# A hybrid decoder layer on eight cores: the long convolution on eight phases of 16 channels instead of four of 32

## The chip, the cores and the metric

The kernel runs on the eight cores of one Trainium2 chip. Each core computes one of the eight prompt sequences (2048 positions) and 16 of the 128 sample rows; the cores exchange nothing. The metric is the device time in microseconds of the slowest core; before the change its median is 735.45 us over three runs (734.94 to 736.65).

## The reference

One layer with two parallel paths. Group A: a gated linear unit, a causal depthwise convolution of width 31, a layer norm over 1024 channels, SiLU and a SiLU gate. Group B: a depthwise convolution of width 4, an RG-LRU recurrence along the sequence, a SiLU gate. Both go through `w_out`, are added to the residual, a per-layer embedding is added, and a root mean square norm ends it.

```python
u = _rmsnorm(h, g_norm)
z = u @ w_in                      # a_val, a_glu, a_gate, b_x, b_gate
v = a_val * jax.nn.sigmoid(a_glu)
v, new_a = _causal_dwconv(v, buf_a, w_dw_a, b_dw_a)        # 31 taps
v = jax.nn.silu(_layernorm(v, ln_g, ln_b)) * jax.nn.silu(a_gate)
xb, new_b = _causal_dwconv(b_x, buf_b, w_conv_b, b_conv_b) # 4 taps
yb, h_last = _rglru(xb, h0, w_r, b_r, w_i, b_i, lam)
yb = yb * jax.nn.silu(b_gate)
h = h + jnp.concatenate([v, yb], axis=-1) @ w_out
h = h + (p @ w_pe) * jax.nn.sigmoid(h @ w_pg)
y = _rmsnorm(h, g_final)
```

## The kernel before

Data lie channels by positions: uT holds the normed x as 8 chunks of 128 channels by 2048 positions in bf16. The 2048 positions are four tiles of 512 (`nt`), and within a tile they are stored by phase, positions of equal remainder modulo 4 together.

**First stage.** SP loads x as 16 DMAs (`load_x`, `xtile`), one per tile and phase, 128 rows of 4 KB at a stride of four rows. ScalarE squares each (`square_x`), GpSimd takes the root (`root_x`), VectorE scales it (`pre_row`), TensorE transposes it (`turn_x`), VectorE writes it into uT (`uT_scale`). Slots 0 to 2 of the main loop already run while the rest is loaded: slot 1 needs loads 4 to 7, slot 2 needs 8 to 11, slot 3 needs 12 to 15.

**Main loop**, 32 slots `u` = (channel chunk u // 4, tile u % 4), written out by hand for each engine in program order. A slot has b_x (`bx`), the 4-tap convolution (`conv_b`), a_val and a_glu (`inproj`), a pass of the long convolution (`conv_a`, some slots two) with its statistics (`stats`), the gates' two matmuls (`gates`) and b_gate (`bg`). ScalarE copies b_x into bxb with a strided write (`bx_copy`), so that `conv_b` sees positions in their order; VectorE's `lru` runs b2, the scan, the state's copy and mixB's product, which reads the scan's result with a stride (`nat`). Weights come in 40 pieces, cast to bf16 by DMAs on GpSimd's queue into a ring of 8 (`cast`); the table `CAST_AT` says in which slot.

**The long convolution.** Values v of a chunk go to DRAM (`write_v`) and come back with 4 phases x 32 channels on the 128 partitions (`spread_v`, into vI). GpSimd builds the matrices T from the taps (`taps`); nine shifts of 512 columns are nine matmuls. A pass covers 32 channels; 32 passes. `taps(i + 2)` waits for pass i. The result goes through ScalarE (`conv_out`, stage), VectorE (`conv_half`: square and bf16 copy) and TensorE (`stats`: sums over channels per phase), and through DRAM (`gather_cv`, `fetch_cv`) back to channels on partitions in cvN.

**Between loop and last stage.** Mean and variance of each position are completed after slot 31 (`mean_i`, `m2_i`, `rstd_i`); `spread(r)` brings them to 128 partitions; then for n = 0 to 31 VectorE subtracts the mean (`center`), GpSimd scales (`rescale`), ScalarE takes SiLU (`silu_ln`), TensorE computes the gate (`gate`), VectorE multiplies (`gated`). TensorE has five PSUM banks in turn; a gate's bank comes free with `gated`. Recurrences 30 and 31 stand among the first centers.

**Last stage.** For 17 tiles of 128 rows: w_out (`mixed`), residual (`add_x`), transposes, w_pg and w_pe (`embed`), norm, store; `load_row` and `store_row` move the rows on SP's queue.

Of the kernel before, what the change touches and what calls it, by code (L numbers as in the profile page):

```python
# [105 lines left out]
def build_nc():  # L106
# [131 lines left out]
    over("free", [128, 2 * TN])  # L238
    rnat = [over(f"rnat{i}", [128, TN]) for i in range(2)]
    mean_i = over("mean_i", [128, TN])  # L240
    m2_i = over("m2_i", [128, TN])
    rstd_i = over("rstd_i", [128, TN])
    esel_sb = over("esel_sb", [128, 4, 128])
    mixA0 = over("mixA0", [128, TN], BF16)
    wr_sb = over("wr_sb", [128, 1024], BF16)
# [66 lines left out]
    def xtile(ap):  # L312
        return ap.rearrange("(n i r) d -> n r i d", n=NT, i=128, r=4)
# [26 lines left out]
    with ExitStack() as es:  # L340
# [1154 lines left out]
```

## Time and profile before

| | before |
|---|---|
| median of the runs | 735.45 us |
| profiled execution, its own time | 735.41 us |
| its span, slowest core (4) | 733.9 us |
| spans of the eight cores | 726.5 to 733.9 us |
| mean granted TensorE clock | 0.960 |
| TensorE busy | 645.9 us (88%) |
| VectorE busy | 447.7 us (61%) |
| ScalarE busy | 382.2 us (52%) |
| GpSimd busy | 240.9 us (33%) |
| DMA | 83.47 MB, mean 114 GB/s |
| packets under 2 KB | 31136 of 52284 |

All comes from one profiled execution. Matmuls are pipelined and their ends are modelled, so the distance between two starts says more than a duration; a few matmul records are missing. A share of the busy time is an average over stages with different limits. The DMA share is the mean busy share of the core's 16 DMA engines. Clock 1.0 is TensorE's upper level, 2.4 GHz, 0.5 the lower, 1.2 GHz.

### The profile page before, as it was taken

The page shows a single profiled execution, that of the slowest core. Times are in us where ns is not written, and L with a number is a line of the kernel's source. Part 1 is how long each engine was busy: PE and PEld are TensorE (multiplying, and loading weights), DVE is VectorE, ACT ScalarE, POOL GpSimd, SP SyncE. Part 2 cuts the span into 40 slices and gives each one's busy share as a digit, 9 for nine tenths or more (in the row PEclk, how much of TensorE's full clock was granted, in tenths as well). Part 3 has the DMA queues.
Part 4 walks back from the last instruction along what each step waited for, and adds up shares of the span by engine and source line. Part 5 has one row for each costly group of instructions (what it writes and reads, how often), then busy time and mean ns, then how long its engine had stood idle before and what let it go on. Part 6 is the DMA issues. An engine that isn't in the chain of part 4 may idle for free.

```text
span 733.9 us, 11551 instructions; the slowest of 8 cores (726.5 to 733.9 us)
## 1 busy us (share of the span) xinstructions
PE 645.9 (88%) x3326; PEld 296.6 (40%) x3384; DVE 447.7 (61%) x586; ACT 382.2 (52%) x555; POOL 240.9 (33%) x269
## 2 busy tenths in 40 slices
PE   7777499999999979999898883899999999999981
PEld 3333244444444434444343331344444444444430
DVE  3354725777786866787867887565335554644443
ACT  3455337664666556656766682566334354433431
POOL 3351225354354443453633414565151000000000
PEclk9899799999999999999999996999999999999996
DMA  8980024526547247364645573721752524222111
GB/s 190 205 214 0 1 79 80 122 58 115 157 91 161 83 77 190 65 162 105 150 87 161 117 197 100 211 72 59 181 185 80 175 87 116 87 62 86 62 58 61
DMA packets 52284, 83.47 MB, mean 114 GB/s; under 512 B 9760, under 2 KB 31136, under 8 KB 51504
## 3 DMA queue, kind: packets, MB, share of 16 engines
q1 hardware_dynamic: 42176, 62.95, 28.2%
q0 software_dynamic: 10048, 19.78, 17.0%
q8 instruction: 30, 0.49, 0.3%
q14 instruction: 30, 0.25, 0.1%
HBM read 81.10 MB, written 30.24 MB: 152 GB/s over the span
## 4 chain that ended last, share of the span: by engine, by line
PE 53%; DVE 16%; issue 11%; ACT 9%; DMA 6%; POOL 1%; DVEq 1%; ACTq 0%; POOLq 0%; SPq 0%
PE psg L448 16%; PE psg L538 16%; PE psg L561 8%; PE psg L513 6%; DVE xb L957 6%; DMA ring<-w_in 5%; DVE xb L951 2%; PE psg L572 2%; ACT th L693 2%; DVE mixB L965 2%; PE psg L472 2%; ACT L693 2%; DVE uT L901 2%; ACT bxb L679 1%; PE psg L481 1%
## 5 line engine op out<-in xcount | busy, mean ns | idle before, releaser
L448 PE MATMUL psg<-uT,ring 128*128 128x512 bf16 x999 | 243.2, 391 | 25.7 <-DMA ring<-w_in 11.4
L448 PEld LDWEIGHTS psg<-uT,ring 128*128 128x128 bf16 x1024 | 99.6, 100 | 152.3 <-issue 45.5
L1169 POOL TENSOR_TENSOR T<-maskb,w_sb 128x1152 bf16<-128x1152 bf16 x32 | 69.9, 2185 | 92.2 <-PE psg L481 90.9
L513 PE MATMUL psg<-uT,ring 128*128 128x512 bf16 x256 | 62.1, 399 | 15.3 <-DVE mixA L980 10.8
L1176 POOL TENSOR_TENSOR asq<-aa 128x512 f32<-128x512 f32 x32 | 35.7, 1116 | 121.0 <-ACT aa L717 121.0
L481 PE MATMUL psg<-vI,T 128*128 128x512 bf16 x281 | 66.6, 379 | 0.9 <-DVE th L943 0.5
L561 PE MATMUL psg<-wpg_sb,h1T 128*128 128x512 bf16 (+1 forms) x268 | 61.1, 379 | 2.6 <-ACT h1T L771 2.3
L538 PE MATMUL psg<-wo_sb,mixB 128*128 128x512 bf16 x252 | 60.3, 379 | 0.2
L756 ACT ACTIVATE h<-cvh 128x1024 bf16<-128x1024 f32 (+1 forms) x17 | 17.9, 1056 | 74.5 <-DVE cvh L987 74.5
L925 DVE SCALAR_TENSOR_TENSOR vch<-th,psg 128x512 bf16<-128x512 f32 x32 | 22.0, 686 | 56.9 <-ACT th L693 56.9
L538 PE MATMUL psg<-wo_sb,cvN 128*128 128x512 bf16 x232 | 55.8, 379 | 0.4
L1198 POOL TENSOR_SCALAR sq<-sq 128x2 f32<-128x2 f32 (+1 forms) x9 | 1.7, 191 | 163.9 <-ACT junkp L779 163.9
L957 DVE TENSOR_TENSOR_SCAN xb<-aa,hst,xb 128x512 f32<-128x512 f32 x24 | 50.0, 2083 | 5.8 <-DVE xb L951 5.8
L679 ACT ACTIVATE bxb<-psg 128x512 bf16<-128x512 f32 x32 | 42.3, 1322 | 20.9 <-PE psg L448 20.9
L1211 POOL TENSOR_TENSOR cvN<-cvN,rnat 128x512 f32<-128x512 f32 x32 | 40.8, 1285 | 36.1 <-DVE cvN L973 29.4
L996 DVE SCALAR_TENSOR_TENSOR thp<-thp,psg 128x512 f32<-128x512 f32 (+1 forms) x34 | 23.2, 683 | 45.9 <-PE psg L572 40.4
L932 DVE TENSOR_TENSOR sqh<-stage 128x512 bf16<-128x512 f32 x32 | 47.0, 1469 | 2.2 <-ACT stage L703 1.5
L513 PEld LDWEIGHTS psg<-uT,ring 128*128 128x128 bf16 x256 | 25.2, 102 | 49.7 <-issue 25.4
L481 PEld LDWEIGHTS psg<-vI,T 128*128 128x128 bf16 x288 | 27.5, 97 | 34.0 <-issue 3.0
L711 ACT ACTIVATE asq<-psg,der 128x512 f32<-128x512 f32 x32 | 21.9, 684 | 36.4 <-DVE xb L951 26.6
L987 DVE TENSOR_TENSOR cvh<-psg,cvh 128x512 f32<-128x512 f32 (+1 forms) x34 | 22.7, 686 | 28.8 <-PE psg L538 28.7
L561 PEld LDWEIGHTS psg<-wpg_sb,h1T 128*128 128x128 bf16 (+1 forms) x272 | 26.3, 97 | 34.4 <-issue 3.0
(171 smaller groups left out, 1014.8 us busy)
## 6 DMA issues: line engine op xcount, KB each, us to landing
ring<-w_in POOLq DMA_DIRECT2D x40, 256.0 KB, 6.8
xrow<-x_p SPq DMA_DIRECT2D x16, 512.0 KB, 11.7
cscr<-stage SPq DMA_DIRECT2D x32, 256.0 KB
cvN<-cscr SPq DMA_DIRECT2D x8, 1024.0 KB, 10.8
cvh<-x_p SPq DMA_DIRECT2D x16, 512.0 KB, 4.5
y_p<-cvh SPq DMA_DIRECT2D x16, 512.0 KB, 3.2
vscr<-vch SPq DMA_DIRECT2D x8, 512.0 KB, 2.6
vI<-vscr SPq DMA_DIRECT2D x32, 128.0 KB
```

Source lines behind the costliest of these rows:

```text
L448: i = pe.matmul(ps[:], lhsT=w[:, kc * 128:(kc + 1) * 128], rhs=uT[:, kc, nt * TN:(nt + 1) * TN], start=(kc == 0), stop=(kc == 7))
L481: i = pe.matmul(ps[:], lhsT=T[i_ % 2][:, dq, :], rhs=vI[:, g, dq:dq + TN], start=(dq == 0), stop=(dq == 8))
L513: i = pe.matmul(ps[:].rearrange("p (n q) -> p n q", q=128), lhsT=slot_of(32 + c)[:, kc * 128:(kc + 1) * 128], rhs=uT[:, kc, :].rearrange(" ...
L538: i = pe.matmul(ps[:R, :], lhsT=lhs, rhs=wo_sb[:, kc, hf * 512:(hf + 1) * 512], start=(kc == 0), stop=(kc == 15))
L561: i = pe.matmul(ps[:R, :], lhsT=h1T[s % 2][:, kc * 128:kc * 128 + R], rhs=wpg_sb[:, kc, hf * 512:(hf + 1) * 512], start=(kc == 0), stop=(k ...
L679: act.activation(out=nat(bxb[:, o:o + TN]), in_=rq(ps[:]), func=AF.Copy).then_inc(a_bx, 1)
L693: act.activation(out=th[k % 2][:], in_=bank_of[("ag", c, nt)][:], func=AF.Tanh, scale=0.5).then_inc(a_th, 1)
L932: dve.tensor_tensor(out=sq16[:], in0=stage[i_ % 2][:], in1=stage[i_ % 2][:], op=ALU.mult).then_inc(v_sq, 1)
L957: dve.tensor_tensor_scan(out=h[:], data0=aa[u % 2][:], data1=h[:], initial=hst[:, u - 1:u] if nt > 0 else 0.0, op0=ALU.mult, op1=ALU.add). ...
L1169: pool.tensor_tensor(out=T[i_ % 2][:].rearrange("p a (b c) -> p (a b) c", c=32), in0=maskb[:].unsqueeze(1).to_broadcast([128, 36, 32]), in ...
L1176: pool.tensor_tensor(out=a2[u % 2][:], in0=aa[u % 2][:], in1=aa[u % 2][:], op=ALU.mult).then_inc(p_a2, 1)
L1211: pool.tensor_tensor(out=cvN[:, n, :], in0=cvN[:, n, :], in1=rnat[n // 8 % 2][:], op=ALU.mult).then_inc(p_mul, 1)
```

## The change

The positions are stored in eight phases instead of four, everywhere: `rq`, `nat`, the row loads, stores and pT. A pass of the long convolution is now two halves of 16 channels with 8 phases on the partitions, each five shifts of 256 columns. Bias, statistics, T, the spread of v and the gathering of the result follow in halves. The taps w2 are loaded by chunk into two buffers. The mean, the variance and the reciprocal have 256 columns. Root and reciprocal come ahead of the last gate exponentials and of `b_first(31)`, and recurrences 30 and 31 go behind `gated(1)` and `gated(4)`. `CAST_AT` casts two pieces in slots 1 mod 4 instead of 3 mod 4.

```diff
-        while _u < 31 and (len(CAST_AT[_u]) >= (2 if _u % 4 == 3 or _u >= 28 else 0 if _u % 4 == 2 else 1) or any(CAST_AT[_u + 1:])):
+        while _u < 31 and (len(CAST_AT[_u]) >= (2 if _u % 4 == 1 or _u >= 28 else 0 if _u % 4 == 2 else 1) or any(CAST_AT[_u + 1:])):
...
+HN = TN // 2
+NP = 8
+NQ = SEQ // NP
+TQ = TN // NP
+DQ = 5
...
-        return ap.rearrange("p (q r) -> p r q", r=4)
+        return ap.rearrange("p (q r) -> p r q", r=NP)
...
-    def xtile(ap):
-        return ap.rearrange("(n i r) d -> n r i d", n=NT, i=128, r=4)
+    def xblock(ap, nt, r):
+        return ap.rearrange("(n i r) d -> n r i d", n=NT, i=TQ, r=NP)[nt, 2 * r:2 * r + 2]
...
-                for dq in range(9):
-                    i = pe.matmul(ps[:], lhsT=T[i_ % 2][:, dq, :], rhs=vI[:, g, dq:dq + TN], start=(dq == 0), stop=(dq == 8))
+                for h in range(2):
+                    for dq in range(DQ):
+                        i = pe.matmul(ps[:, h * HN:(h + 1) * HN], lhsT=T[i_ % 2][:, h, dq, :], rhs=vI[:, g, h, dq:dq + NQ],
+                                      start=(dq == 0), stop=(dq == DQ - 1))
...
+                    act.wait_ge(v_var, 1)
+                    act.activation(out=m2_i[:], in_=m2_i[:], func=AF.Sqrt, bias=EPS).then_inc(a_std, 1)
                 if BG_FIRST[u]:
                     gate_exp(u)
...
-            lru(NU - 2)
-            center(0)
-            center(1)
-            lru(NU - 1)
-            center(2)
-            center(3)
...
+            for n in range(NU + 4):
                 if n < NU:
                     center(n)
-                gated(n - 4)
+                if n >= 4:
+                    gated(n - 4)
+                if n == 5:
+                    lru(NU - 2)
+                if n == 8:
+                    lru(NU - 1)
...
-                pool.tensor_tensor(out=T[i_ % 2][:].rearrange("p a (b c) -> p (a b) c", c=32),
-                                   in0=maskb[:].unsqueeze(1).to_broadcast([128, 36, 32]),
+                n = 2 * DQ * NP
+                pool.tensor_tensor(out=T[i_ % 2][:].rearrange("p h a (b c) -> p (h a b) c", c=16),
+                                   in0=maskb[:].unsqueeze(1).to_broadcast([128, n, 16]),
...
+                if g == 3 and c + 2 < 8:
+                    pool.wait_ge(p_T, i_ + 1)
+                    load_w2(c + 2)
...
-                    sp.dma_start(out=xrow[4 * t + r][:], in_=xtile(x_p)[t, r]).then_inc(d_x[4 * t + r], 16)
+                    sp.dma_start(out=xrow[4 * t + r][:], in_=xblock(x_p, t, r)).then_inc(d_x[4 * t + r], 16)
...
-                sp.dma_start(out=vI[:, g, 8:8 + TN], in_=vscr[c][32 * g:32 * g + 32].rearrange("p r q -> r p q")).then_inc(d_vI[g], 16)
+                for h in range(2):
+                    o = 32 * g + 16 * h
+                    sp.dma_start(out=vI[:, g, h, 4:4 + NQ], in_=vscr[c][o:o + 16].rearrange("p r q -> r p q")).then_inc(d_vI[g], 16)
...
-                src = xtile(x_p)[s % 4, s // 4] if s < 16 else x_s[:, :]
-                sp.dma_start(out=row(s)[:R], in_=h2v(src)).then_inc(d_row[b], 16)
+                if s < 16:
+                    for k in range(2):
+                        sp.dma_start(out=row(s)[TQ * k:TQ * (k + 1)], in_=h2v(xblock(x_p, s % 4, s // 4)[k])).then_inc(d_row[b], 16)
```

On SP's queue, from the last loads of x to the first passes: xrow is a tile of x, vch and vscr are v on its way to DRAM, vI is v by phases, cscr the result in DRAM; the shape is the destination's. Before:

```order
L1296 DMA xrow_114<-x_p 128x1024
L1296 DMA xrow_115<-x_p 128x1024
L1301 DMA vscr<-vch_73 128x2048
L1301 DMA vscr<-vch_74 128x2048
L1310 DMA vI<-vscr 128x1x512 x4
L1316 DMA cscr<-stage_68 4x32x512
L1310 DMA vI<-vscr 128x1x512
```

And now:

```order
L1327 DMA xrow_115<-x_p 128x1x1024
L1327 DMA xrow_116<-x_p 128x1x1024
L1332 DMA vscr<-vch_73 128x2048
L1332 DMA vscr<-vch_74 128x2048
L1343 DMA vI<-vscr 128x1x256 x8
L1351 DMA cscr<-stage_68 8x16x256 x2
L1343 DMA vI<-vscr 128x1x256 x2
```

The loads of x keep their number and place; their destination now carries a third dimension of 1, as vI's always did, because the source has three. The spreads and gatherings are twice as many and half as long.

On VectorE, from slot 31 to the first gated products: xb is the recurrence (its three rows end with mixB's product), cvN the centered convolution, mixA a gated product. Before:

```order
L938 SCALAR_TENSOR_TENSOR thi_61<-thi_61,xb_55 128x512
L1072 RECIPROCAL rstd_i<-m_i 128x512
L951 SCALAR_TENSOR_TENSOR xb_54<-thi_60,asq_58 128x512
L957 SCALAR_TENSOR_TENSOR xb_54<-aa_62,hst,xb_54 128x512
L960 COPY hst<-xb_54 128x1
L965 SCALAR_TENSOR_TENSOR mixB<-xb_54,thg_64 128x512
L973 TENSOR_TENSOR cvN<-cvN,pss 128x512 x2
L951 SCALAR_TENSOR_TENSOR xb_55<-thi_61,asq_59 128x512
```

And now:

```order
L1088 RECIPROCAL rstd_i<-m_i 128x256
L956 SCALAR_TENSOR_TENSOR thi_61<-thi_61,xb_55 128x512
L991 TENSOR_TENSOR cvN<-cvN,pss 128x512 x5
L999 TENSOR_TENSOR mixA_137<-psg,cvN 128x512
L991 TENSOR_TENSOR cvN<-cvN,pss 128x512
L999 TENSOR_TENSOR mixA_138<-psg,cvN 128x512
L969 SCALAR_TENSOR_TENSOR xb_54<-thi_60,asq_58 128x512
L975 SCALAR_TENSOR_TENSOR xb_54<-aa_62,hst,xb_54 128x512
L978 COPY hst<-xb_54 128x1
L983 SCALAR_TENSOR_TENSOR mixB<-xb_54,thg_64 128x512
```

Five centers and two gated products now come ahead of recurrence 30.

On TensorE one pass in the loop, between a piece of a_glu and the gates: T is the matrices of the taps, pss the statistics. Before:

```order
L448 MATMUL psg<-uT,ring_46 128x512 x8
L481 MATMUL psg<-vI,T_76 128x512 x9
L486 MATMUL pss<-cvh,blkb 128x512
L487 MATMUL pss<-sqh,blkb 128x512
L494 MATMUL psg<-xbh,wri_82 128x512
```

And now:

```order
L458 MATMUL psg<-uT,ring_46 128x512 x8
L492 MATMUL psg<-vI,T_76 128x256 x10
L500 MATMUL pss<-cvh,blkb 128x256 x2
L500 MATMUL pss<-sqh,blkb 128x256 x2
L509 MATMUL psg<-xbh,wri_83 128x512
```

The pass stays where it was in the slot.

## Rows read from the trace of the kernel before

**Rows 1.** Stages: window, length, PE, PEld, DVE, ACT, POOL busy (instructions), clock, DMA share, GB/s

```profile
2.00:52.00 50.00, 38.16 (x192) 17.45 (x196) 20.30 (x27) 21.93 (x37) 20.12 (x42) 0.90 0.95 222
52.00:89.00 37.00, 23.39 (x147) 11.46 (x147) 23.56 (x30) 19.11 (x32) 7.04 (x15) 0.89 0.02 2
110.00:398.00 288.00, 269.00 (x1364) 122.19 (x1392) 214.04 (x253) 181.54 (x252) 129.72 (x119) 0.99 0.50 114
454.00:517.00 63.00, 58.52 (x300) 26.13 (x300) 34.74 (x55) 36.44 (x58) 36.59 (x31) 0.96 0.43 123
```

**Rows 2.** DMA issues: count, KB each, median us to landing where known

```profile
ring<-w_in POOLq DMA_DIRECT2D x40, 256.0 KB, 6.8
xrow<-x_p SPq DMA_DIRECT2D x16, 512.0 KB, 11.7
...
vI<-vscr SPq DMA_DIRECT2D x32, 128.0 KB
```

**Rows 3.** Windows of 1 us, columns as Rows 1: spreads of v alone; full engines

```profile
110.00:111.00 1.00, 0.50 (x3) 0.30 (x4) 0.53 (x2) 1.00 (x3) 0.00 (x0) 1.00 0.27 97
...
436.00:437.00 1.00, 1.00 (x7) 0.42 (x5) 0.94 (x1) 0.99 (x2) 0.94 (x2) 1.00 1.06 414
```

**Rows 4.** Timeline, first stage: start, us, engine, line, operation, [idle before <-releaser]

```profile
75.27 1.05 ACT L662 ACTIVATE junk<-xrow 128x1024 bf16<-128x1024 f32 x1
...
89.15 3.57 PE L448 MATMUL psg<-uT,ring 128*128 128x512 bf16 x8 [1.25 <-DVE uT L901]
```

**Rows 5.** Timeline, one convolution pass, taps and scan beside it; a scan without taps

```profile
224.61 2.11 PE L481 MATMUL psg<-vI,T 128*128 128x512 bf16 x9
226.56 0.38 PE L486 MATMUL pss<-cvh,blkb 128*128 128x512 bf16 x1
...
226.88 2.11 POOL L1169 TENSOR_TENSOR T<-maskb,w_sb 128x1152 bf16<-128x1152 bf16 x1 [2.93 <-PE psg L481]
...
227.23 2.84 DVE L957 TENSOR_TENSOR_SCAN xb<-aa,hst,xb 128x512 f32<-128x512 f32 x1 [0.24 <-DVE xb L951]
...
264.08 1.28 DVE L957 TENSOR_TENSOR_SCAN xb<-aa,hst,xb 128x512 f32<-128x512 f32 x1 [0.24 <-DVE xb L951]
```

**Rows 6.** Chain of waits that ended last, slots 12 to 15: start, us, what

```profile
199.55 0.61 ACT th L693
...
209.40 4.83 DMA ring<-w_in
...
224.93 0.61 ACT th L693
...
239.23 0.81 PE psg L448 x3
```

**Rows 7.** Timeline, TensorE, last stage: eight transposes and what follows

```profile
542.31 0.61 PE L550 MATMUL pss<-identb,h 128*128 128x128 bf16 x8
542.75 0.59 PE L538 MATMUL psg<-wo_sb,mixA 128*128 128x512 bf16 x2
```

**Rows 8.** Groups by line: busy us, mean ns, idle before; strided (L679, L965) and not

```profile
L679 ACT ACTIVATE bxb<-psg 128x512 bf16<-128x512 f32 x32 | 42.3, 1322 | 20.9 <-PE psg L448 20.9
...
L965 DVE SCALAR_TENSOR_TENSOR mixB<-xb,thg 128x512 bf16<-128x512 f32 x30 | 32.7, 1090 | 0.4 <-issue 0.3
...
L943 DVE SCALAR_TENSOR_TENSOR thg<-thg,psg 128x512 f32<-128x512 f32 x30 | 20.4, 679 | 2.9 <-ACT thg L728 2.9
...
L693 ACT ACTIVATE th<-psg 128x512 f32<-128x512 f32 x32 | 19.1, 597 | 28.5 <-PE psg L448 28.3
```

**Rows 9.** Timeline between loop and gates: recurrence 30, centers, first gated product, gate 4

```profile
440.48 0.63 DVE L951 SCALAR_TENSOR_TENSOR xb<-thi,asq 128x512 f32<-128x512 f32 x1
...
443.82 1.27 DVE L973 TENSOR_TENSOR cvN<-cvN,pss 128x512 f32<-128x512 f32 x2
...
453.07 0.68 DVE L980 TENSOR_TENSOR mixA<-psg,cvN 128x512 bf16<-128x512 f32 x1
...
453.89 6.36 PE L513 MATMUL psg<-uT,ring 128*128 128x512 bf16 x16 [10.85 <-DVE mixA L980]
```

More of the change, by code:

```diff
@@ L237, in build_nc @@
     o_s = o2[0]
-    over("free", [128, 2 * TN])
     rnat = [over(f"rnat{i}", [128, TN]) for i in range(2)]
[L240 to L243, printed above, removed]
+    mean_i = over("mean_i", [128, NQ])
+    m2_i = over("m2_i", [128, NQ])
+    rstd_i = over("rstd_i", [128, NQ])
+    esel_sb = over("esel_sb", [128, NP, 128])
+    over("gap", [128, 768])
     mixA0 = over("mixA0", [128, TN], BF16)
+    mixA1 = over("mixA1", [128, TN], BF16)
     wr_sb = over("wr_sb", [128, 1024], BF16)
@@ L503, in spread @@
                     pe.wait_ge(v_sub, 8 * (r - 1))
-                pe.matmul(psS[r % 2][:], lhsT=esel_sb[:, r, :], rhs=mean_i[:], start=True, stop=True)
                 ps = bank(("es", r))
-                pe.matmul(ps[:], lhsT=esel_sb[:, r, :], rhs=rstd_i[:], start=True, stop=True).then_inc(e_es, 1)
+                for t_, b_ in ((mean_i, psS[r % 2]), (rstd_i, ps)):
+                    for h in range(2):
+                        i = pe.matmul(b_[:, h * HN:(h + 1) * HN], lhsT=esel_sb[:, 2 * r + h, :], rhs=t_[:], start=True, stop=True)
+                i.then_inc(e_es, 1)
             def gate(n):
@@ L699, in conv_out @@
                 if i_ >= 2:
-                    act.wait_ge(d_ret[i_ % 2], 16 * (i_ // 2))
+                    act.wait_ge(d_ret[i_ % 2], 32 * (i_ // 2))
                     act.wait_ge(v_cv16, i_ - 1)
                     act.wait_ge(v_sq, i_ - 1)
-                act.activation(out=stage[i_ % 2][:], in_=bank_of[("cv", i_)][:], func=AF.Identity, scale=0.5,
-                               bias=bdwi_sb[:, i_:i_ + 1]).then_inc(a_cv, 1)
+                for h in range(2):
+                    i = act.activation(out=stage[i_ % 2][:, h * HN:(h + 1) * HN], in_=bank_of[("cv", i_)][:, h * HN:(h + 1) * HN],
+                                       func=AF.Identity, scale=0.5, bias=bdwi_sb[:, 2 * i_ + h:2 * i_ + h + 1])
+                i.then_inc(a_cv, 1)
             def gate_exp(u):
@@ L1064, in _ @@
                     dve.wait_ge(a_msq, 1)
[L1065 removed]
+                    dve.tensor_tensor(out=m2_i[:], in0=psS[1][:, 0:NQ], in1=m2_i[:], op=ALU.subtract).then_inc(v_var, 1)
                     lru(NU - 3)
+                    dve.wait_ge(a_std, 1)
+                    dve.reciprocal(out=rstd_i[:], in_=m2_i[:]).then_inc(v_rln, 1)
                 if BG_FIRST[u]:
@@ L1315, in gather_cv @@
                 sp.wait_ge(a_cv, i_ + 1)
-                sp.dma_start(out=cscr[c][32 * g:32 * g + 32].rearrange("p r q -> r p q"), in_=stage[i_ % 2][:]).then_inc(d_ret[i_ % 2], 16)
+                for h in range(2):
+                    o = 32 * g + 16 * h
+                    sp.dma_start(out=cscr[c][o:o + 16].rearrange("p r q -> r p q"), in_=stage[i_ % 2][:, h * HN:(h + 1) * HN]).then_inc(d_ret[i_ % 2], 16)
             def fetch_cv(c):
-                sp.wait_ge(d_ret[0], 32 * (c + 1))
-                sp.wait_ge(d_ret[1], 32 * (c + 1))
+                sp.wait_ge(d_ret[0], 64 * (c + 1))
+                sp.wait_ge(d_ret[1], 64 * (c + 1))
                 if c == 0:
@@ L1338, in store_row @@
                 sp.wait_ge(v_y, s + 1)
-                dst = xtile(y_p)[s % 4, s // 4] if s < 16 else y_s[:, :]
-                sp.dma_start(out=h2v(dst), in_=row(s)[:R]).then_inc(d_row[s % NROW], 16)
+                if s < 16:
+                    for k in range(2):
+                        sp.dma_start(out=h2v(xblock(y_p, s % 4, s // 4)[k]), in_=row(s)[TQ * k:TQ * (k + 1)]).then_inc(d_row[s % NROW], 16)
+                else:
+                    sp.dma_start(out=h2v(y_s[:, :]), in_=row(s)[:R]).then_inc(d_row[s % NROW], 16)
             sp.dma_start(out=vecs_sb[:].rearrange("p a b -> p (a b)"), in_=vecs).then_inc(d_vecs, 16)
```

124 lines of the change are left out of this document (65 added, 59 removed).

## The prediction

> **What bounds the kernel now.** I read the busy time by stage first. From 110 to 398 us (slots 4 to 28 of the main loop) TensorE is busy 269 of 288 us, VectorE 214, ScalarE 182, GpSimd 130: a loop near TensorE's pace. Between the loop and the gates TensorE idles 10.85 us in one piece [rows 9], and the gates (454 to 517) take 63 us of which 58.5 are busy [rows 1]. In the first stage (2 to 52 us) the DMA engines are full, 0.95 of sixteen; from 52 to 89 they are nearly idle, 0.02, and work that has piled up is done [rows 1].
>
> Next the DMA issues: x comes in 16 loads of 512 KB, all through SP's queue, median 11.7 us to landing; the spreads of v come as 128 KB each [rows 2]. Then windows of one microsecond, to see how many engines a transfer has. While nothing but spreads of v moves, the share is 0.27 of sixteen engines at 97 GB/s; with a transfer on all of them it is 1.06 at 414 GB/s [rows 3].
>
> Last, the chain of waits, for what sits between two stretches of TensorE work in the loop [rows 6].
>
> **The load of x (the largest term).** Before, each load of 512 KB has 128 rows at one stride on both sides. Now the source is `[nt, 2r:2r+2]` of "n r i d": 2 x 64 x 1024, a stride of one row outside and of eight inside, which cannot be one dimension; the destination keeps 128 partitions. Nothing splits it, while the loads and stores of the last stage are cut into two DMAs of 64 rows each. The trace of before has just such a pair: a spread of v goes from 4 x 32 x 512 to 128 partitions, and it runs at 0.27 x 16 = 4.3, so four engines, 97 / 4 = 24.3 GB/s each [rows 3]. The outermost count of the smaller side sets the number of engines. With an outermost 2 the x load gets two.
>
> The Trainium skill states it as a rule, in "DMA: Bandwidth & Descriptors", "Why a DMA increments its semaphore by 16 and not by 1": the number of engines is the largest up to 16 that divides the size of the slowest dimension of both sides. By that rule 128 and 4 give four, and the trace agrees (0.27 of sixteen); 128 and 2 give two. By the rule the sum is the one below, without it 719 us (first rival).
>
> Price: 16 x 512 KB = 8.39 MB. Per engine 24.3 GB/s (97 / 4) to 25.9 (414 / 16) [rows 3], so two move 48.5 to 51.8 GB/s: 173 to 162 us. The first eight weight pieces of 256 KB written (twice that read) [rows 2] are cast over all sixteen engines in the same stretch: 2.1 to 4.2 MB / 16 is 131 to 262 KB on each, 5 to 11 us more on the two. With the start at 1.5 us the last tile lands at 168 to 186. I take 174, since packets of a 4 KB row should reach the upper rate. Before, tile 15 was squared at 75.3, and the third slot's end hung behind it: squares, the sample row's root, its scaling, recurrence 0, tanh, two scalings into uT, then TensorE's bx(3) at 89.15 [rows 4]. That is 13.9 us; some of it was backlog that will be gone, so 12 (11 to 14). Slot 3 then starts at 174 + 12 = 186 in place of 89.15: **+97 us** (+90 to +111). Nothing hides it: slot 3 needs tiles 12 to 15, and 52 to 89 is all the slack there was. Queued behind the x loads on SP are only v's first write and spreads, which need slot 3 anyway.
>
> **The convolution.** A pass is now 10 matmuls of 256 columns for 9 of 512. Nine take 226.56 - 224.61 = 1.95 us [rows 5], 0.217 each. Is a weight load hidden behind 256 columns? Eight transposes of 128 columns, each with its own load, take 542.75 - 542.31 = 0.44, 0.055 each [rows 7], so even 128 columns cover it, and 256 cost 0.107: 1.07 a pass, 0.88 saved, 32 x 0.88 = 28 us if TensorE alone set the pace. (If load and columns added up: 0.16, 1.62 a pass, 11 us.)
>
> It doesn't set it alone. In a group of four slots the chain leaves TensorE twice: from the tanh at 199.55 to the weight piece that lands at 214.2, and from 224.93 to TensorE's next piece at 239.23 [rows 6]. Each of the two holds about two passes that TensorE runs beside it, whose saving only lengthens a wait. Only the pass after 214 is on the chain: 0.88. But the end of a pass releases GpSimd's taps (226.88, 2.11 us), and the scan beside them takes 2.84 in place of 1.28 [rows 5]: it ends after the taps do. Taps that start 0.88 sooner and take 1280 / 1152 as long (+0.23) let the scan end 0.65 sooner, in both chains. 0.88 + 2 x 0.65 = 2.2 a group, 7 groups: 15 us. ScalarE's output of a pass in two halves adds a fixed cost, about 0.2 us a slot, beside the chain mostly; I take 2 off. **-13 us** (-28 to +8).
>
> The +8 is the price of strides. The copy into bxb writes bf16 at a step of 4 elements and takes 1322 ns where a tanh of the same size takes 597; mixB's product reads f32 at a step of 4, 1090 where an unstrided one takes 679 [rows 8]. Steps become 8. From nothing to once more the difference: 0.73 + 0.41 = 1.14 in one chain a group, x 7 = 8. I take nothing, by the same rows: each access has left its neighbour already.
>
> The Trainium skill, "SBUF — State Buffer", "Door 1: The DMA port swizzle (why [64,N] ≈ [32,N])", has lines of 16 bytes, within which a stride is free: 4 f32, 8 bf16. The trace disagrees at a step of 4, where 679 became 1090 [rows 8]; by that rule a step of 8 f32 (32 bytes) is what begins to cost, 0.41 x 7 = 3 us more, and the measured row decides.
>
> The weight pieces' casts move from double at slots 3 mod 4 to double at 1 mod 4. The piece that TensorE waited for at 209.40 (4.83) [rows 6] is still cast in the same slot, behind the same instructions, with one transfer less at its back; TensorE comes 0.88 or more sooner, so the wait stays. w2 in eight small loads costs GpSimd one issue per group, under its idle time. The spreads get eight engines and half the bytes each: sooner, and not on the chain.
>
> **Between loop and gates.** Gate 4 needs the bank that gated(0) frees. Before, recurrence 30 ran from 440.48 to 443.82, then center(0) and (1), then recurrence 31, and gated(0) came at 453.07; TensorE idled 10.85 and started at 453.89, at half speed: 16 matmuls in 6.36 us where 3.41 would do [rows 9]. Now five centers (5 x 0.64 = 3.2 us) stand ahead of gated(0). Center(0) waits for the spread alone, so it comes 0 to 3.3 us sooner; root and reciprocal, sooner and on 256 columns, gain within that and not beside it. I take 1.2: 442.6 + 3.2 + 0.7 = 446.5, gate 4 at 446.8 with its wait, -7.1. The recurrences then stand after gated(1) and gated(4): 3.3 us each, 6.7, and about 1.1 for the scaled states, where VectorE's 0.64 + 0.68 a gate leave 1.71 - 1.32 = 0.4 to spare. By the order of banks (gate n needs gated(n - 4)) TensorE waits about 2.7 us at gate 6 and 3.6 at gate 9, 6.3. The slow stretch cost 2.9; part of it will go, part come back at those waits; I take 2.2 off. **-3 us** (-9 to +3). Behind the last recurrence on SP are the loads of wo, now some 8 us later, still 40 us ahead of their use.
>
> **Sum.** Against the profiled execution (735.41, span 733.9; the median of the runs is 735.45): 735.4 + 97 - 13 - 3 = **816 us**. Its own range: 735.4 + 90 - 28 - 9 = 788 to 735.4 + 111 + 8 + 3 = 857.
>
> **Rivals.**
> 1. The x load spreads over sixteen engines all the same, for instance because the destination's 128 decides. For it: the profile has no transfer with an outermost 2. Against it: the same pair of shapes with a 4 ran on four engines. Then 735.4 - 13 - 3 = 719 us, faster. It decides from eight engines up: 8.39 MB at 8 x 24.3 GB/s is 43 us, done by the 52 us of before. Chance 0.12.
> 2. Two engines, and the loop slows too: GpSimd's taps cost by the run (80 runs of 16 in place of 36 of 32), 2.11 x 80 / 36 = 4.7 us. Against it: nothing in the rows shows a price per run. The scan then ends 4.7 - 2.11 - 0.88 = 1.7 later in both chains; less the pass, 2 x 1.7 - 0.88 = 2.5 a group, 18 us, with the strides 26 in place of -13: 855 us. Chance 0.06.
> 3. The forecast, 0.82.
>
> A change within 0.2% (1.5 us) could not be told from none. Only rival 1 is faster: 0.12, with 0.01 within 0.2% and 0.87 slower. The range leaves out rival 1 and the top end: 786 to 850.
>
> **What would show it.** Right: from about 10 to 170 us a DMA share of 0.12 to 0.2 and some 50 GB/s; ScalarE's squares waiting for x about 10 us a tile; bx(3) near 186; then loop slots about 0.5 us shorter, scans still stretched, 256-column matmuls 0.107 apart; gate 4 some 15 us after gate 0, two waits after it; the last stage as before, 217 us. Wrong: a full DMA share in the first 50 us and tile 15 landed by 60 (rival 1); taps above 3 us (rival 2); a bx copy of 1.6 us or more (the strides).

## The result: 859.75 us, 1.168 times the time before, 44 us above the forecast

The changed kernel takes 859.75 us (median; lowest 858.51) against 735.45 before: a ratio of 1.168 (95% interval 1.164 to 1.173). The forecast was 816 with a range of 786 to 850. The direction was right, the size was not. Some executions were disturbed and count in no comparison: from the experiments on, a time is the median of the undisturbed ones (so 727.7 us where the texts put on record take 728.7), and for two kernels that left a single one, given without a ratio.

Where the 124 us went, by the three stretches of the prediction, read on the slowest core of each trace:

| stretch | before | after | change | forecast |
|---|---|---|---|---|
| start to bx(3) | 89.15 | 195.68 | +106.5 | +97 |
| bx(3) to the last gates(31) of the loop | 342.3 | 362.7 | +20.5 | -13 |
| gates(31) to the end of the span | 302.5 | 299.7 | -2.8 | -3 |

(gates(31) starts at 431.40 before and at 558.41 after.) The first and third lines are near their terms. The middle one misses by 33.5 us.

The stages of the changed kernel, columns as in [rows 1]:

```profile
52.00:89.00 37.00, 17.54 (x76) 7.89 (x76) 6.46 (x9) 9.09 (x13) 6.73 (x14) 0.68 0.28 69
120.00:150.00 30.00, 8.04 (x42) 4.52 (x42) 8.68 (x12) 6.70 (x13) 2.19 (x6) 0.56 0.13 53
180.00:196.00 16.00, 3.56 (x27) 2.19 (x28) 11.35 (x15) 5.11 (x9) 1.91 (x4) 0.50 0.01 4
196.00:559.00 363.00, 307.67 (x1759) 154.94 (x1758) 252.91 (x299) 250.09 (x329) 157.87 (x142) 0.94 0.49 110
```

From 120 to 150 us almost nothing but x moves: 0.13 x 16 = 2.1 engines, 53 GB/s. Before, 0.95 of sixteen were busy in the first stage [rows 1]. In the last line TensorE is busy 308 of 363 us; the same stretch of before, 343 us, had 317. TensorE does less and waits more, and its granted clock over the stretch is 0.94 where it was 0.98.

The squares of x, the last work ahead of slot 3, and the groups of the page that answer to [rows 8] and to the taps of [rows 5] (busy us, mean ns of one, idle before and its releaser):

```profile
L679 ACT ACTIVATE junk<-xrow 128x1024 bf16<-128x1024 f32 x16 | 17.2, 1074 | 112.4 <-DMA xrow<-x_p 112.4
L696 ACT ACTIVATE bxb<-psg 128x512 bf16<-128x512 f32 x32 | 78.1, 2458 | 26.0 <-PE psg L458 26.0
L1192 POOL TENSOR_TENSOR T<-maskb,w_sb 128x1280 bf16<-128x1280 bf16 x32 | 76.5, 2392 | 77.3 <-PE psg L492 77.2
L931 DVE CAST xbh<-xb 128x512 bf16<-128x512 f32 x32 | 27.5, 859 | 61.8 <-ACT xb L703 61.8
L509 PE MATMUL psg<-xbh,wri 128*128 128x512 bf16 x32 | 13.4, 418 | 47.3 <-DVE xbh L931 40.2
```

ScalarE waited 112 us for x. The copy into bxb takes 2458 ns where it took 1322 [rows 8]: this is the mark ("1.6 us or more") that the prediction named as fatal to its stride price. T costs 2392 ns, far from the 4.7 us of the second rival. And the matmuls of the gates wait 40.2 us for VectorE's cast of xb; before, such waits were 6.4 us in 3.

One such place in the timeline of the changed kernel (start, us, engine, line, operation, idle before it):

```profile
269.51 2.43 ACT L696 ACTIVATE bxb<-psg 128x512 bf16<-128x512 f32 x1
270.36 1.26 PE L492 MATMUL psg<-vI,T 128*128 128x256 bf16 x10 [0.97 <-DVE thg L961]
271.44 0.92 ACT L703 ACTIVATE xb<-psg,vecs_sb 128x512 f32<-128x512 f32 x1
271.84 2.33 POOL L1192 TENSOR_TENSOR T<-maskb,w_sb 128x1280 bf16<-128x1280 bf16 x1 [1.00 <-PE psg L492]
272.53 1.92 DVE L931 CAST xbh<-xb 128x512 bf16<-128x512 f32 x1 [2.32 <-ACT xb L703]
...
274.92 0.38 PE L509 MATMUL psg<-xbh,wri 128*128 128x512 bf16 x1 [2.86 <-DVE xbh L931]
```

Read it downwards. The copy of bx ends late, so xb ends late. The convolution, now short, ends early and releases GpSimd's T. So the cast of xb, which alone takes 0.43 us, falls beside T and takes 1.92. The gates' matmuls wait 2.86 us for it; in 15 slots they wait for this cast, 40.2 us in all.

Some of these waits cost more than their length. The next one of the same trace, and the first two groups of sixteen matmuls behind it:

```profile
300.16 0.38 PE L509 MATMUL psg<-xbh,wri 128*128 128x512 bf16 x1 [2.86 <-DVE xbh L931]
301.32 5.18 PE L458 MATMUL psg<-uT,ring 128*128 128x512 bf16 x16 [0.57 <-DVE vch L943]
307.20 3.62 PE L458 MATMUL psg<-uT,ring 128*128 128x512 bf16 x16
```

Sixteen matmuls that take 3.62 us at the upper clock level take 5.18 behind the two waits: the granted clock is 0.50 from 302 to 304 us, and 1.00 again from 305 on. The wait at 274.92 had no such tail.

### The profile page after: what moved, and what is told of

It is laid out like the page before. It is cut to its first block, busy times and chain, and to the rows that moved or that the text cites. A ratio compares the mean times of both kernels' runs of the same rounds, so it can differ in the third digit from the quotient of the medians.

```text
span 858.1 us, 12008 instructions; the slowest of 8 cores (853.2 to 858.1 us)
## 1 busy us (share of the span) xinstructions
PE 649.9 (76%) x3496; PEld 317.0 (37%) x3496; DVE 449.3 (52%) x586; ACT 425.6 (50%) x589; POOL 251.4 (29%) x276
## 4 chain that ended last, share of the span: by engine, by line
PE 50%; SPq 17%; DVE 10%; ACT 9%; issue 7%; DMA 5%; POOL 1%; DVEq 0%; ACTq 0%; POOLq 0%
PE psg L458 16%; SPq L1327 15%; PE psg L555 14%; PE psg L578 6%; PE psg L530 5%; DMA xrow<-x_p 4%; DVE xb L969 3%; PE psg L492 2%; DVE xb L975 2%; PE psg L482 2%; ACT bxb L696 2%; PE psg L589 2%; SPq L1385 2%; ACT xb L703 1%; DVE xbh L931 1%
## 5 line engine op out<-in xcount | busy, mean ns | idle before, releaser
L458 PE MATMUL psg<-uT,ring 128*128 128x512 bf16 x1024 | 262.8, 411 | 12.4 <-DVE uT L919 6.4
L458 PEld LDWEIGHTS psg<-uT,ring 128*128 128x128 bf16 x1024 | 104.0, 104 | 152.5 <-issue 59.4
L1192 POOL TENSOR_TENSOR T<-maskb,w_sb 128x1280 bf16<-128x1280 bf16 x32 | 76.5, 2392 | 77.3 <-PE psg L492 77.2
L436 PE MATMUL psg<-identb,xn 128*128 128x128 bf16 x128 | 15.1, 302 | 103.2 <-DVE xn L910 103.2
L696 ACT ACTIVATE bxb<-psg 128x512 bf16<-128x512 f32 x32 | 78.1, 2458 | 26.0 <-PE psg L458 26.0
L943 DVE SCALAR_TENSOR_TENSOR vch<-th,psg 128x512 bf16<-128x512 f32 x32 | 21.9, 686 | 101.8 <-ACT th L710 101.7
L679 ACT ACTIVATE junk<-xrow 128x1024 bf16<-128x1024 f32 x16 | 17.2, 1074 | 112.4 <-DMA xrow<-x_p 112.4
L530 PE MATMUL psg<-uT,ring 128*128 128x512 bf16 x256 | 59.8, 388 | 12.3 <-DVE cvN L999 6.6
L931 DVE CAST xbh<-xb 128x512 bf16<-128x512 f32 x32 | 27.5, 859 | 61.8 <-ACT xb L703 61.8
L436 PEld LDWEIGHTS psg<-identb,xn 128*128 128x128 bf16 x128 | 12.4, 138 | 107.9 <-issue 107.9
L509 PE MATMUL psg<-xbh,wri 128*128 128x512 bf16 x32 | 13.4, 418 | 47.3 <-DVE xbh L931 40.2
L1217 POOL TENSOR_SCALAR ssq<-ssq 128x1 f32<-128x1 f32 (+1 forms) x17 | 3.4, 201 | 145.5 <-ACT junk L679 144.9
```

The source lines that it names most:

```text
L436: i = pe.transpose(out=b16(ps)[:, kc * 128:(kc + 1) * 128], in_=xn16[k % 8][:, kc * 128:(kc + 1) * 128], identity=identb[:])
L458: i = pe.matmul(ps[:], lhsT=w[:, kc * 128:(kc + 1) * 128], rhs=uT[:, kc, nt * TN:(nt + 1) * TN], start=(kc == 0), stop=(kc == 7))
L530: i = pe.matmul(ps[:].rearrange("p (n q) -> p n q", q=128), lhsT=slot_of(32 + c)[:, kc * 128:(kc + 1) * 128], rhs=uT[:, kc, :].rearrange(" ...
L696: act.activation(out=nat(bxb[:, o:o + TN]), in_=rq(ps[:]), func=AF.Copy).then_inc(a_bx, 1)
L931: dve.tensor_copy(out=xb16[:], in_=xb[u % 3][:]).then_inc(v_xb16, 1)
L1192: pool.tensor_tensor(out=T[i_ % 2][:].rearrange("p h a (b c) -> p (h a b) c", c=16), in0=maskb[:].unsqueeze(1).to_broadcast([128, n, 16]), ...
```

## The experiments

**The load of x.** First the changed kernel with one edit: each tile of x comes in two transfers of 64 rows.

```diff
-sp.dma_start(out=xrow[4 * t + r][:], in_=xblock(x_p, t, r)).then_inc(d_x[4 * t + r], 16)
+for k in range(2):
+    sp.dma_start(out=xrow[4 * t + r][TQ * k:TQ * (k + 1)], in_=xblock(x_p, t, r)[k]).then_inc(d_x[4 * t + r], 16)
```

> The changed kernel, with each tile of x loaded in two transfers of 64 rows (one phase each) instead of one transfer whose source is 2 x 64 x 1024. Theory A (the source's outer size of 2 leaves the load two DMA engines of sixteen, and that alone delays the first main slot): the engines' busy share at the start goes back from 0.13 to about 0.7, the product bx(3) starts at 89 to 92 us as before the change instead of 195.7, and the time is 859.8 - 106.5 = 753 us (747 to 759). Rival B (the order of the rows in HBM, or SyncE's longer list of descriptors, is what slows the load): the load stays slow, bx(3) after 180 us, the time above 840 us. Rival C (the late start also costs clock later in the loop, the 20.5 us that the loop lost are partly its doing): bx(3) at 90, but the loop from bx(3) to the last gates under 352 us instead of 362.7, and the time 733 to 745 us.

Measured: 756.8 us, ratio to before 1.028 (1.025 to 1.031). bx(3) in its timeline, and TensorE's longest wait in its loop (us, times, longest):

```profile
91.06 3.57 PE L458 MATMUL psg<-uT,ring 128*128 128x512 bf16 x8 [1.25 <-DVE uT L919]
```

```profile
PE psg L509 <- DVE xbh L931: 40.1, 15, 2.9
```

bx(3) starts at 91.06, and the last gates at 454.8: the loop takes 363.7 us, as in the changed kernel, so the late start costs the loop nothing later; rivals B and C fall. The shape of the transfer is worth 103 us, the loop keeps its +21.

Then the opposite: the kernel before, with only the source of x reshaped to an outer size of 2, 4 and 8.

```diff
-in_=xtile(x_p)[t, r]
+in_=x_p.rearrange("(n i r) d -> n r i d", n=NT, i=64, r=8)[t, 2 * r:2 * r + 2]
```

> The kernel before the change, with the load of each tile of x taken from a source of shape 2 x 64 x 1024 (the shape that the change gives it) and nothing else changed; rows therefore go to other partitions than the rest of the kernel takes them for, and the output is of a permuted sequence. Theory A (that shape alone leaves two DMA engines): DMA share 0.13 while x loads, bx(3) at 190 to 198 us, time 735.5 + 106 = 842 us (835 to 848). Rival B (the delay comes from other parts of the change): time within 5 us of 735.

> The kernel before the change, with the load of each tile of x taken from a source of shape 4 x 32 x 1024; rows go to other partitions, so the output is of a permuted sequence. Theory A (the number of engines follows the source's outer size): four engines, share about 0.25 and 105 GB/s while x loads; 8.39 MB then take 80 us instead of 158, so the last tile lands near 95 instead of 174 us and bx(3) starts at 105 to 120; time 750 to 766 us. Rival I (only a size below some bound is split badly; four get sixteen engines): bx(3) at 89, 735 us. Rival J (four get two as well): 842 us.

> The kernel before the change, with the load of each tile of x taken from a source of shape 8 x 16 x 1024; rows go to other partitions, so the output is of a permuted sequence. With e5_before_x2 (0.13 of the engines, 53 GB/s, bx(3) at 197.8) and e8_before_x4 (bx(3) at 117.9) it is the third point. Theory A (as many engines as the source's outer size): eight engines could carry 210 GB/s, 8.39 MB in 40 us beside the weights; the load is then no longer what bx(3) waits for, which starts at 89 to 93; 735 to 739 us. Rival P (each halving of the engines costs the same): 745 us or more.

| outer size of the source | time | ratio to before | bx(3) |
|---|---|---|---|
| 128 (before) | 735.45 | 1 | 89.15 |
| 8 | 740.0 | 1.005 (1.002 to 1.008) | 99.84 |
| 4 | 764.7 | 1.040 (1.037 to 1.043) | 117.93 |
| 2 | 841.8 | 1.143 (1.139 to 1.147) | 197.80 |

The rows of outer size 2, from 120 to 150 us, and of outer sizes 4 and 8, from 2 to 52:

```profile
120.00:150.00 30.00, 7.14 (x40) 4.38 (x40) 6.61 (x10) 5.48 (x10) 2.20 (x6) 0.56 0.13 53
```

```profile
2.00:52.00 50.00, 30.99 (x144) 14.29 (x144) 10.93 (x17) 13.54 (x23) 10.44 (x25) 0.76 0.45 115
```

```profile
2.00:52.00 50.00, 31.14 (x160) 15.07 (x162) 17.79 (x25) 17.32 (x29) 17.05 (x37) 0.82 0.69 153
```

The share rises with the outer size: 0.13 alone for two, and with the weights beside x 0.45 and 0.69 where 128 rows gave 0.95 [rows 1]. Theory A holds at 2 and 4. At 8 it expected bx(3) at 89 to 93 and got 99.84, with a time some 4 us over before: by the theory, eight engines are nearly enough, not quite.

**The copy of bx.** On top of the split load, the copy out of PSUM was written in one run of 512 (values of other positions), then put in the order of the positions with the stride on the PSUM side (same values as the reference asks).

```diff
-act.activation(out=nat(bxb[:, o:o + TN]), in_=rq(ps[:]), func=AF.Copy)
+act.activation(out=bxb[:, o:o + TN].rearrange("p (q r) -> p q r", r=8),
+               in_=ps[:].rearrange("p (r q) -> p q r", r=8), func=AF.Copy)
```

> As e1_split, and ScalarE's copy of the bx product out of PSUM writes its 512 columns in one contiguous run (the reordering of the phases into positions is left out, so the values are those of other positions). It shows what the strided write costs the loop. Theory A (the copy at a write step of 8 bf16 elements, 2.46 us instead of 1.32, is what turned the loop's expected gain into a loss): the copy takes 0.6 us, 1.86 us less, the wait of the gates' matmuls for VectorE's cast of xb shrinks from 2.9 us to under 1.5, and the time is 25 to 45 us below e1_split, so 708 to 728 us if that is at 753. Rival D (the loop is slower for its 256-column matmuls, the doubled conv_out, or the casts and the second root that now lie under GpSimd's taps): the time is within 8 us of e1_split.

> As e1_split, but the copy of bx goes in the order of the positions: it reads PSUM at a step of 64 float32 (256 bytes) and writes bf16 contiguously; same values as the changed kernel. The cost of such a read is in no trace so far; its bounds are the plain copy (0.6 us) and the copy with the strided write (2.46 us). Theory A (only the small-element write with a stride is dear on ScalarE): 0.6 to 1.0 us a copy, time within 6 us of e2_split_plain, some 715 to 730 us, which would be below both kernels. Rival E (ScalarE pays for either side's stride, as the float32 read of PSUM too leaves a line with each element): 1.5 to 2.5 us a copy, time 740 to 755 us.

Measured: 729.0 us with the plain copy (ratio 0.990, 0.987 to 0.993) and 727.7 with the strided read (0.989, 0.986 to 0.992), 28 and 29 us below the split load alone: rivals D and E fall. Of the second, the instructions on the tile bxb (ns min/median/max, first and last start), the last gates in the timeline, and TensorE's longest waits in the loop:

```profile
L696 ACT ACTIVATE bxb<-psg x32: 578/596/609, 26.6 to 415.4; 128x512 bf16<-128x512 f32 x32
```

```profile
424.14 0.58 PE L509 MATMUL psg<-xbh,wri 128*128 128x512 bf16 x1 [2.63 <-DVE xbh L931]
```

```profile
PE psg L458 <- DMA ring<-w_in: 11.4, 5, 3.4
PE psg L458 <- DVE vch L943: 8.5, 7, 1.4
PE psg L509 <- DVE xbh L931: 7.4, 4, 2.9
```

Reading PSUM at a step of 256 bytes costs nothing that shows (596 ns for 597 of the unstrided tanh), writing bf16 at a step of 16 bytes quadruples the operation (2458). With the stride moved to the other side the wait for the cast falls from 40 to 7.4 us. This version computes all the reference asks for and is faster than both kernels; against the one before by 1.1%. I had 715 to 730 for it.

Part of these 29 us is the clock. The loop of the split load with the write step of 8, then with the strided read (columns as in [rows 1]), and TensorE's matmuls on uT in each:

```profile
91.00:455.00 364.00, 309.72 (x1757) 155.56 (x1758) 252.45 (x299) 250.56 (x328) 158.02 (x142) 0.94 0.50 110
89.00:424.00 335.00, 295.92 (x1756) 152.69 (x1756) 244.26 (x299) 202.06 (x329) 158.29 (x142) 0.97 0.54 118
```

```profile
L458 PE MATMUL psg<-uT,ring 128*128 128x512 bf16 x880 | 220.9, 404 | 6.6 <-DVE vch L943 2.4 <-DVE thg L961 1.6 <-DVE uT L919 1.3
L458 PE MATMUL psg<-uT,ring 128*128 128x512 bf16 x880 | 208.7, 387 | 22.7 <-DMA ring<-w_in 11.4 <-DVE vch L943 8.5 <-DVE thg L961 1.6
```

The same 880 matmuls take 12.2 us less where TensorE waits less for the cast and has the higher clock.

Is the step by itself the price? The kernel before was run with a write step of 8, and with the stride on the PSUM side.

```diff
-act.activation(out=nat(bxb[:, o:o + TN]), in_=rq(ps[:]), func=AF.Copy)
+act.activation(out=bxb[:, o:o + TN].rearrange("p (q r) -> p r q", r=8), in_=ps[:].rearrange("p (r q) -> p r q", r=8), func=AF.Copy)
```

> The kernel before the change, with the copy of bx written at a step of 8 bf16 instead of 4 (the PSUM bank read as eight rows of 64); nothing else changed, and the positions inside a tile of bx are mixed, so the output is that of other positions. Theory A (the step of the write alone sets the price): the copy takes 2.45 us instead of 1.32, and the loop grows. Each microsecond of the copy's busy time moved the loop by 28.9 / 59.5 = 0.49 in the changed kernel; 36.2 us more busy time give 18 us, so 753 us (747 to 762). Rival H (the copy is dear in the changed kernel for another reason, such as GpSimd's or VectorE's traffic beside it): 1.3 to 1.5 us a copy, 735 to 738 us.

> The kernel before the change, with only ScalarE's copy of bx put in the order of the positions (PSUM read at a step of 128 float32, bf16 written contiguously; same values). The copy should go from 1.32 to about 0.60 us, as the step of 64 float32 did in the changed kernel (2.45 to 0.60). Theory A (the copy's 1.86 us gave 28.9 us of loop in the changed kernel because gates' matmuls waited 40 us for the cast behind it; before the change that wait is 6.4 us in 3): the 0.73 us a copy give 3 to 10 us, so 726 to 733 us. Rival F (all of the copy is on the path in every second slot as in the changed kernel, 28.9 / 59.5 of the 23.3 us of copies saved): 11 us, about 724 us, which would leave nothing to the rest of the change. Rival G (the bound is the weights' DMA ring, 10.7 us in 5 waits): under 2 us, 734 to 736.

Measured: 747.2 us at step 8 (ratio 1.017, 1.014 to 1.019), 733.6 with the strided read (0.997, 0.995 to 0.999). The groups of ScalarE at step 8:

```profile
L679 ACT ACTIVATE bxb<-psg 128x512 bf16<-128x512 f32 x32 | 78.3, 2455 | 22.9 <-PE psg L448 22.9
L686 ACT ACTIVATE xb<-psg,vecs_sb 128x512 f32<-128x512 f32 x32 | 28.6, 892 | 1.1 <-DVE mixB L965 0.5 <-PE psg L472 0.5
```

2455 ns in a kernel where nothing else is new: the step alone sets it, and rival H falls. The next instruction is longer too, 892 ns instead of 692. The time at step 8 lies on the low edge of what I expected. The second run ends just above theory A's range, and nearer to rival G: where the copy is not late, taking its stride away gives 2 us.

**What is left.** Next the changed kernel as the prediction had priced it: x on sixteen engines, write step 4.

```diff
-act.activation(out=nat(bxb[:, o:o + TN]), in_=rq(ps[:]), func=AF.Copy)
+act.activation(out=bxb[:, o:o + TN].rearrange("p (q r) -> p r q", r=4), in_=ps[:].rearrange("p (r q) -> p r q", r=4), func=AF.Copy)
```

> As e1_split, but the copy of bx is written at a step of 4 bf16, as before the change (1.32 us; the positions inside a tile are mixed, so the values are those of other positions). It is the changed kernel as the prediction priced it: stride at nothing, x on sixteen engines. The prediction's own terms give 735 - 13 - 3 = 719. Theory A with what the runs showed since (e1_split 756.9 at 2.45 us, e3_split_pos 728.7 at 0.60 us; 28.9 us of loop for 59.5 us of copies, and before the change 12 us for 36.2, 2 us for 23.3: the first tenths count little and the later ones more): 732 to 738 us, gates' wait for the cast of xb 10 to 20 us in the loop; so the prediction's -13 was too large even at its own price of the copy. Rival M (the -13 was right and the stride took all the rest): 719 to 724 us.

> e11_split_w4 once more, for an interval (it had one undisturbed time, 743.8 us): the changed kernel with x on sixteen engines and the copy of bx at the old step of 4 (positions inside a tile mixed). Theory A: 741 to 746 us, so 5 to 10 us above the kernel before, and the prediction's -13 for the loop was some 20 us too large even without the dearer copy. Rival T (that run was disturbed): 732 to 738 us.

The first had a single time, 743.8 us, above the 732 to 738 expected. The repeat gave 743.2, ratio 1.013 (1.007 to 1.018). The prediction's own terms would be 719. So the dearer copy costs 756.8 - 743.2 = 13.6 us by the times, and these spread: the repeat's go from 740.0 to 747.4. By the traces it is more. bx(3) starts at 90.30 in the repeat, and the last gates here:

```profile
436.62 0.48 PE L509 MATMUL psg<-xbh,wri 128*128 128x512 bf16 x1 [2.55 <-DVE xbh L931]
```

The loop takes 346.3 us: 16.4 less than in the changed kernel, 4.0 more than before, where I had 13 less. So 17 to 20 us of the miss in the loop are not the stride. Two pieces of the chain of waits, of before and then of the repeat (start, us, what):

```profile
248.15 0.06 DVE vch L925
...
248.76 0.69 DVE xb L951
...
249.68 2.82 DVE xb L957
```

```profile
240.22 2.34 DVE xbh L931
...
255.32 0.06 DVE vch L943
...
255.93 2.61 DVE xb L969
...
258.76 1.30 DVE xb L975
```

Before, T lay beside the scan: 0.69 + 2.82 = 3.51 us for product and scan together. Now it lies beside the product ahead of the scan: 2.61 + 1.30 = 3.91. T that starts sooner did not free the chain; it moved on to the neighbour. And in other slots it meets the cast of xb, 2.34 us for 0.43. It does not stretch everything: vch, which reads one of its operands from PSUM, keeps its 0.69 us beside T in all twelve slots where they meet. The whole loop, of before and then of the repeat (products, and scans that carry a state over):

```profile
L951 DVE SCALAR_TENSOR_TENSOR xb<-thi,asq 128x512 f32<-128x512 f32 x28 | 26.1, 931 | 0.0
L957 DVE TENSOR_TENSOR_SCAN xb<-aa,hst,xb 128x512 f32<-128x512 f32 x21 | 45.5, 2165 | 5.1 <-DVE xb L951 5.1
```

```profile
L969 DVE SCALAR_TENSOR_TENSOR xb<-thi,asq 128x512 f32<-128x512 f32 x28 | 42.6, 1520 | 0.0
L975 DVE TENSOR_TENSOR_SCAN xb<-aa,hst,xb 128x512 f32<-128x512 f32 x21 | 28.7, 1367 | 5.1 <-DVE xb L969 5.1
```

Together 71.6 us before and 71.3 after: what left the scan came back in the product. The clock has a share as well: 0.95 in this loop for 0.98, and the matmuls on uT take 211.3 us for 856, where before 858 took 206.0.

Is that meeting the cost? GpSimd was made to wait for the cast before it builds T, with the copy at step 8 and with the strided read.

```diff
 for i_ in EARLY_AT[u]:
     if i_ + 2 < NU:
+        pool.wait_ge(v_xb16, u + 1)
         taps(i_ + 2)
```

> e1_split (756.9 us, write step 8), with one more wait: GpSimd's first construction of T in a slot waits until VectorE's cast of xb of that slot is done, so that the two no longer run side by side. Theory Q (the cast of 1.9 us beside T, against 0.43 us alone, is a good part of what the gates wait for; its mean of 860 ns goes back to 430): the wait of the gates' matmuls goes from 40.1 us in 15 down by 15 x 1.5 us, the loop is 10 to 20 us shorter, 738 to 748 us. Rival R (T then comes late and the convolution waits for it): the waits go over to the convolution's matmuls, time within 3 us of e1_split or above. Rival S (the cast is not on the path): no change.

> e3_split_pos (728.7 us, copy of bx in the order of positions), with the same wait of GpSimd for the cast of xb. There the cast takes 538 ns on average, so the collision is rare. Theory Q: 0 to 4 us faster, 724 to 729 us. Rival R (T late): 2 to 8 us slower.

Measured: 758.1 us (1.031, 1.027 to 1.035) and 727.4 (0.992, 0.988 to 0.996). Neither is faster than its base. Waits of TensorE in the first:

```profile
PE psg L509 <- DVE xbh L931: 21.9, 12, 2.7
PE psg L458 <- DVE vch L943: 12.7, 11, 1.4
```

The cast is back at 427 ns and its wait nearly halved from 40.1 to 21.9, as theory Q said. The time isn't: 10 us of waits turned up behind vch, and the loop, from 92.88 to 454.61, takes 361.7 us for the 363.7 of its base. Theory Q, which had the time at 738 to 748, had the mechanism of the cast and not its worth. Which of the meetings with T holds the loop, whether it is ScalarE's longer work (its output of the passes alone grew from 21.9 to 26.8 us by the halves), and how much of it is the clock, these runs don't settle.

**The order.** On the version with the strided read, two parts of the change were taken back singly: the last recurrences ahead of the gated products with the root after the loop, and the old slots of GpSimd's casts.

```diff
-                if n == 5:
-                    lru(NU - 2)
-                if n == 8:
-                    lru(NU - 1)
+            lru(NU - 2)
+            center(0)
+            center(1)
+            lru(NU - 1)
```

```diff
-        while _u < 31 and (len(CAST_AT[_u]) >= (2 if _u % 4 == 1 or _u >= 28 else ...
+        while _u < 31 and (len(CAST_AT[_u]) >= (2 if _u % 4 == 3 or _u >= 28 else ...
```

> e3_split_pos (728.7 us), with the order between the loop and the gated products put back to that of before: the last two recurrences ahead of the products, the root and reciprocal of the variance after the last conv_out and the loop. It prices that part of the change by itself. Theory A (what the prediction gave it: gate 4 came 22.1 us after gate 0 before and 14.6 us after the change, but later waits take back most): 3 us slower than e3_split_pos, 731 to 733 us. Rival K (the recurrences ahead of the products were the bound of that stretch): 7 us slower, 736. Rival L (nothing is left of it): within 1 us.

> e3_split_pos (728.7 us), with the rule that spreads GpSimd's casts of weights over the slots put back to that of before (two casts in the fourth slot of each group instead of in the second). Theory A (where the casts lie is worth little: the ring waits are 11.4 us in 5 with it and were 10.7 before): within 3 us of e3_split_pos. Rival N (the new places are what keeps the ring supplied): 5 to 12 us slower, with ring waits of 15 us or more. Rival O (VectorE's cast of xb under GpSimd's taps is lighter by the old places): 3 to 6 us faster.

The old order of the tail gave 725.8 us (0.987, 0.985 to 0.989), where I expected 3 us more than with the new one: it is 2 less, and the intervals of the two overlap (0.986 to 0.992 for the new). The wait moved as forecast, but in vain. TensorE at gate 4 in the new order and then in the old, on the version with the strided read:

```profile
439.19 5.94 PE L530 MATMUL psg<-uT,ring 128*128 128x512 bf16 x16 [4.50 <-DVE mixA L999]
446.97 1.10 PE L522 MATMUL pss<-mean_i,esel_sb 128*128 128x256 f32 x4 [1.84 <-DVE cvN L999]
...
458.42 11.73 PE L530 MATMUL psg<-uT,ring 128*128 128x512 bf16 x40 [2.92 <-DVE cvN L999]
```

```profile
442.66 6.46 PE L530 MATMUL psg<-uT,ring 128*128 128x512 bf16 x16 [10.27 <-DVE mixA L1000]
448.95 1.03 PE L522 MATMUL pss<-mean_i,esel_sb 128*128 128x256 f32 x4
```

One wait of 10.27 became 4.50 + 1.84 + 2.92 = 9.26, the 1.0 left being less than these runs can tell. From the last gates to the end it is 302.7 us in the new order's trace, 301.8 in the old one's and 302.5 before. The old places of the casts left a single time, 728.1 us; it speaks for theory A (little or nothing), but is inconclusive.

## Why the prediction missed

- **Two engines for x: right; the term 9.5 us too small.** +106.5 for +97, inside its +90 to +111. The share (0.13 for 0.12 to 0.2) and rate (53 for 48.5 to 51.8 GB/s) came as forecast. At 53 GB/s 8.39 MB take 158 us, but the last tile was squared at 181.8: the loads began at 1.5 us, and the rest, some 22 us, went while weights moved on the same engines, where I had 5 to 11. With x alone the squares come 10.0 us apart, beside the weights twice 13.7 and 14.4. From the last square to bx(3) it took 13.9 us, as before, and not 12.
- **Strides priced at nothing: wrong.** "Each access has left its neighbour already" was argued from the step of 4 and is false for the copy. It grew by 1.14 us, beyond even my upper bound of 0.73, and cost 13.6 us by the times, 16.4 by the loops of the two traces. For mixB's float32 read the same sentence was right: 1103 ns for 1090.
- **-13 for the convolution: wrong apart from the stride.** The pass itself took what I worked out, ten matmuls in 1.1 us, and TensorE's busy time in the loop fell. The step that failed is that taps which start sooner "let the scan end 0.65 sooner, in both chains". T stretches also the product ahead of the scan, 0.68 to 2.6 us, and the cast of xb; coming sooner, it fell on these, product and scan took 0.4 us more in the slots shown, and over the loop 71.3 us for 71.6. The gates' waits for the cast rose from 6.4 to 18.7 us (14.8 + 3.9). A second step missing from the sum is the clock, 0.95 for 0.98 in a loop with more waits: 5 to 6 us on the matmuls on uT. At the old price of the copy the whole change costs 8 us instead of gaining 16. How the 17 us that the loop's trace lies above my term divide among these is not shown: the one experiment that kept T off the cast gave no time back. The saving shows only where the copy is short: 727.7 against 733.6 us for the kernel before with the same copy, 6 us.
- **-3 between loop and gates: the waits came as forecast, the gain isn't shown.** In the changed trace gate 4 starts 14.6 us after gate 0 (forecast 15), and that stretch to the end is 2.8 shorter; but the order taken back alone costs nothing, so the -2.8 can't be put down to it.
- **The rivals** fell as the prediction's marks said: no sixteen engines, no price per run for T.

Sum of the miss of 44 us: 9.5 for x, 14 to 16 for the stride, 17 to 20 for the convolution's term, of which the meetings with T and the clock are seen in the traces and not priced one by one.

The rule weighed on the stride bears a second look. The Trainium skill, "SBUF — State Buffer", "Door 1: The DMA port swizzle (why `[64,N]` ≈ `[32,N]`)", has lines of 16 bytes and a penalty for each access that crosses to a new line. A bf16 step of 4 (8 bytes) puts two elements on a line and a step of 8 (16 bytes) one; a float32 step of 4 (16 bytes) puts one there already, and a step of 8 can do no worse. The runs agree with both: the copy is dearer at 8 than at 4 (2455 against 1322 ns), mixB is not (1103 against 1090). I had taken a float32 step of 4 for free by the rule, found 1090 ns against it, and let that dismiss it for the copy too. What the runs do not bear out is a free bf16 step of 4: 1322 ns against 592 with the stride on the other side.

## What to carry to other kernels

When an edit changes the access pattern of a transfer, write down the outermost size of both sides as the hardware will see them; a size of 2 cost 103 us here, and cutting the transfer at that dimension gave it back. When it changes the step of a write, bound the price by the factor already in the trace (597 to 1322 ns, so twice again), not by one more difference; and put the stride on the PSUM read if there is one. A saving on TensorE in a loop that other engines pace is worth a fraction. Before counting what an engine released sooner will free, list what else it will then lie beside, and look whether the waits left over lower TensorE's granted clock.

## What the runs showed of the hardware that I had not expected

ScalarE, 512 columns from PSUM to bf16: 0.60 us contiguous, 1.32 at a write step of 4 elements, 2.45 at 8, and 0.60 again when the stride (256 bytes) is on the PSUM side. After the copy at step 8 the next activation takes 0.89 us instead of 0.69.

The price of the same 1.13 us a copy was much the same in both kernels, 12 us before the change and 14 in the changed one; but the 0.73 below it gave 2 us before and 15.5 after.

Beside GpSimd's T of 2.1 to 2.3 us, VectorE's cast, scan, and product with both operands in SBUF take 2.3, 2.8 and 2.6 us in most slots instead of 0.43, 1.28 and 0.68; the product with an operand in PSUM keeps its 0.69.
